# Order of two early loads: second weight unit and x tile of part 1

### Which function is being tuned?

```python
h = rms_norm(x, norm_mix[layer])
proj = h @ w_in[layer] + b_in[layer]
q_a, k_c, v_c, k_s, v_s, k_w, v_w, g_a, q_b, k_b, v_b = split_columns(proj)
...
x = x + jnp.concatenate([o_a, o_b], axis=-1) @ w_out[layer]
h = rms_norm(x, norm_ffn[layer])
x = x + (jax.nn.silu(h @ w_gate[layer]) * (h @ w_up[layer])) @ w_down[layer]
return rms_norm(x, norm_final)
```

### What was edited?

The list of loads starts with the first x tile, the first weights and now also the weights of unit 1; the x tile of part 1, which stood third, becomes fourth. Nothing else is edited.

```diff
-    first = [("x", 0), ("w", 0)]
+    first = [("x", 0), ("w", 0), ("w", 1)]
     return first + [load for load in loads if load not in first], used_at
```

### What did one profiled run look like?

How to read it: one execution, slowest core, us unless ns; L and a number is a source line. 1 busy time by engine, 2 the same in 40 slices (tenths; PEclk the granted TensorE clock), 3 DMA queues, 4 the chain that set the end, 5 groups by cost and what they waited for, 6 DMA issues and landing times.

```text
span 664.4 us, 6114 instructions; the slowest of 8 cores (656.4 to 664.4 us)
## 1 busy us (share of the span) xinstructions
PE 525.4 (79%) x2528; PEld 254.4 (38%) x2528; DVE 137.6 (21%) x277; ACT 119.6 (18%) x235; POOL 14.5 (2%) x28
## 2 busy tenths in 40 slices
PE   3799999999997799999998666666666666665663
PEld 2678886866686335543332111111111111111111
DVE  2665642165312734420000000000000000000002
ACT  4444231211224635421000000000000100000001
POOL 0000000000202300000000000000000000000000
PEclk9899999999999699999999999999999999999999
DMA  7999976688999999699999999999999999999991
GB/s 207 341 322 270 246 229 196 222 270 239 296 334 336 345 306 312 237 312 345 342 340 342 321 344 334 351 341 334 346 342 339 340 343 336 342 338 341 346 337 74
DMA packets 31960, 203.32 MB, mean 306 GB/s; under 512 B 3595, under 2 KB 4875, under 8 KB 9788
## 3 DMA queue, kind: packets, MB, share of 16 engines
q1 hardware_dynamic: 29756, 199.99, 90.3%
q10 hardware_dynamic: 2176, 2.94, 2.2%
HBM read 202.34 MB, written 2.67 MB: 309 GB/s over the span
## 4 chain that ended last, share of the span: by engine, by line
DMA 50%; PE 45%; POOL 1%; DVE 1%; ACT 1%; issue 0%; SPq 0%; DVEq 0%
PE bank L1108 43%; DMA raw_prob<-w_ff 10%; DMA raw<-w_ff 10%; DMA raw_x<-w_down 5%; DMA raw<-w_down 5%; DMA raw_block<-w_down 5%; DMA raw_prob<-w_down 5%; DMA raw_kv_c<-w_down 5%; DMA bias<-bias_scratch 2%; DMA raw<-w_kv 2%; PE bank L1254 2%; POOL bias L653 1%; DMA raw<-x_t 1%; ACT prob L708 0%; DVE w_lo L882 0%
## 5 line engine op out<-in xcount | busy, mean ns | idle before, releaser
L1108 PE MATMUL bank<-x_lo,w_hi 128*128 128x512 f32 (+1 forms) x224 | 86.5, 386 | 13.7 <-DVE w_lo L916 10.4
L1108 PE MATMUL bank<-raw,x_g 128*64 128x512 f32 x320 | 74.6, 600 | 25.9 <-DMA raw<-w_ff 25.9
L1108 PE MATMUL bank<-x_hi,w_lo 128*128 128x512 f32 (+1 forms) x224 | 84.9, 379 | 0.0
L1108 PE MATMUL bank<-x_hi,w_hi 128*128 128x512 f32 (+1 forms) x224 | 84.7, 378 | 0.0
L1108 PE MATMUL bank<-raw,h_act 128*64 128x512 f32 x160 | 38.7, 605 | 23.1 <-DMA raw<-w_down 23.1
L1108 PEld LDWEIGHTS bank<-x_lo,w_hi 128*128 128x128 f32 x224 | 43.1, 192 | 26.2 <-DVE w_lo L916 10.9
L1080 DVE TENSOR_TENSOR h_act<-silu,bank 128x256 f32<-128x256 f32 x11 | 4.6, 421 | 223.1 <-ACT silu L846 223.1
L1108 PEld LDWEIGHTS bank<-raw,x_g 128*64 128x64 f32 x320 | 20.8, 136 | 76.1 <-DMA raw<-w_ff 43.7
L1108 PEld LDWEIGHTS bank<-x_hi,w_lo 128*128 128x128 f32 x224 | 43.1, 192 | 7.9 <-issue 0.2
L1108 PEld LDWEIGHTS bank<-x_hi,w_hi 128*128 128x128 f32 x224 | 42.9, 192 | 8.0
L882 DVE TENSOR_TENSOR w_lo<-raw,w_hi 128x1536 fp32r<-128x1536 f32 (+1 forms) x14 | 23.5, 1681 | 53.0 <-ACT w_hi L671 53.0
(11 more groups left out here) (184 smaller groups left out, 505.0 us busy)
## 6 DMA issues: line engine op xcount, KB each, us to landing
raw<-w_ff SPq DMA_DIRECT2D x40, 1024.0 KB, 33.5
raw<-w_down SPq DMA_DIRECT2D x20, 1024.0 KB, 33.9
raw<-w_q SPq DMA_DIRECT2D x14, 1024.0 KB, 11.9
raw_prob<-w_ff SPq DMA_DIRECT2D x13, 1024.0 KB, 33.5
raw<-w_out SPq DMA_DIRECT2D x10, 1024.0 KB, 16.9
raw<-w_kv SPq DMA_DIRECT2D x12, 768.0 KB, 15.2
raw_v<-w_ff SPq DMA_DIRECT2D x8, 1024.0 KB, 30.0
raw_x<-w_ff SPq DMA_DIRECT2D x8, 1024.0 KB, 32.2
```

Source lines behind the costliest of these rows:

```text
L1108: return nc.tensor.matmul(dst, lhs, rhs, start=start, stop=stop, skip_group_check=True)
```

### What were the times without the change?

| | before |
|---|---|
| time, median of 3 runs | 665.25 us (664.06 to 684.31) |
| profiled execution, its own time | 666.2 us |
| its span, slowest core (of 656.4 to 664.4 us) | 664.4 us |
| TensorE busy | 525.4 us, 79% |
| VectorE, ScalarE busy | 137.6 us, 119.6 us |
| DMA, mean over the span | 306 GB/s, 203.32 MB |
| chain that ended last | DMA 50%, TensorE 45% |

### What happened to the run time?

Change in run time: -0.52%.

| | before | changed |
|---|---|---|
| time, median of 20 runs each | 667.62 us (663.19 to 705.47) | 662.15 us (660.60 to 703.17) |
| ratio to before | | 0.9948, 95% interval 0.9934 to 0.9963 |
| profiled execution, its own time | 666.2 us | 665.0 us |
| span of its slowest core | 664.4 us | 663.2 us |

The ratio is 3.5 us less (2.5 to 4.4). Both medians hold runs in which cores of one die showed a lower clock and took longer; every ratio, every mean over cores and every mean span here is taken without such runs and such cores. The spans of single executions differ by more than the change is worth (the changed kernel's slowest core from 660.6 to 665.0 us), so spans of two profiles say little here. The start of the kernel says it plainly.

The account below looks back on a forecast made before the run. The prediction took the start as bound by arrival of first tiles, then TensorE alone carrying the chain for 122 us. From 665.25 us it took 3 to 3.5 us, nearly all the early gain: 662.0 us, range 659.8 to 665.2.

Parts of the forecast that it names:

- the sum behind it: Whole kernel: 665.25 us less 3 to 3.5 us, nearly all of the early gain, gives 662.0 us.
- The landing of the weights: Kernel start: weights of the second unit, issued before the x tile, land near 17.5 us instead of about 21.0 us.
- The wait of 3.30 us: Before the second unit: TensorE's idle 3.30 us go, as the low part is done near 21.1 us.
- The return: Before the third unit: its weights still arrive at about 27.3 us, so 1.5 us of waiting comes back.
- The gain of the early stretch: First units on TensorE: net gain between 1.8 and 3.3 us, likeliest 3.
- a longer second unit: Behind the old wait: first matmul took 0.79 us, so the old second unit ran longer than 7.9 us.
- Nearly all of it was to reach the end: After the early units: TensorE alone carries the chain for 122 us, so nearly all of the gain reaches the end.
- Full carry: From early units to the end: every later stage starts as TensorE frees places, so time moves by the same shift.
- The rival on the slower side: Third unit: x tile 2.6 us later makes TensorE wait longer than was saved, about 667 us; no separate chance given.

### Why the prediction held, and which step of it missed

The main cause: TensorE stood idle for 3.31 us (mean of the cores) because the weights of unit 1, the second unit, were queued behind an x tile needed later, and in that wait, or on one core 0.5 us behind it, its clock fell on six of eight cores. With the weights issued first the waits shrank to 0.81 us, the clock stayed at 1.00, and the work behind began 4.4 us earlier; the kernel became 3.5 us faster (ratio 0.9948, 0.9934 to 0.9963). With the new order kept, but the weights of unit 1 not split before the x tile had landed, TensorE waited 3.37 us again and the ratio was 1.0000 (0.9983 to 1.0017): without the shorter wait nothing of the gain is left.

Point by point:

- The forecast was 662.0 us (659.8 to 665.2), and the median is 662.15 us. The time held; the sum behind it did not hold in every term. That the two agree to 0.15 us is chance: the sum started from 665.25 us, the median of three runs, and the median of 20 runs of the same kernel is 667.62 us. The ratio, 3.5 us less, is the fairer measure of the forecast gain of 3 to 3.5 us.
- The landing of the weights was to come 3.5 us earlier, worked out from the size of the x tile in front. ScalarE, which waits for that landing, started on them 3.34 us earlier in the mean (21.88 to 18.54 us). This step was right.
- The wait of 3.30 us was to vanish in front of unit 1 and 1.5 us of waiting to come back in front of unit 2, the third unit, so that at least 1.8 us stayed gained. In the mean 0.38 us stayed in front of unit 1 and 0.43 us came in front of unit 2. The return was sized too large: between the two units TensorE computes the bias tables, six matmuls of 1.57 us together, which the forecast had left out, and the 36 matmuls of unit 1 took 8.4 us (22.01 to 30.39 us on core 7) instead of the 7.9 us of the forecast, whose 0.22 us each was a mean that holds shorter matmuls too. What is left of both waits together is 0.81 us, so the waiting saved is 2.5 us.
- The gain of the early stretch was put between 1.8 and 3.3 us, likeliest 3. This is the step that failed: it is 4.4 us. The first matmul after the old wait was seen to take 0.79 us, and from it a longer second unit was read, but as a gain inside the 3.3 us rather than on top. The matmuls at the lower clock were a term of their own: 1.7 us in the mean, up to 2.85 us on one core (124.02 less 121.17 us for the same 556 matmuls behind the wait). With the old load order and the wait filled by 12 spare matmuls, the clock stayed up, the work behind those 556 matmuls started 1.84 us earlier and the ratio was 0.9983 (0.9964 to 1.0002). The sum then took off 3 to 3.5 us, which goes beyond its own upper bound of 3.3 us.
- Nearly all of it was to reach the end, since later loads are issued as TensorE frees places. The bias load did start earlier, at 193.57 us instead of 196.69 us on the slowest cores of the two profiles. With TensorE held back by 40 spare matmuls (9.23 us) in the changed kernel, its work at about 145 us began 8.07 us later and the time rose by 7.3 us (about 5 to 9). Of the 4.4 us of the change, 3.5 us (2.5 to 4.4) show in the time. About half of the missing 0.9 us is gone before the feed-forward network: its first matmul, which reads raw_v and x_g, started at 288.22 us instead of 292.17 us in the mean of the cores, 3.95 us earlier. Whether the rest is lost in the feed-forward stream or is noise, these runs don't settle: with the wait put back, the cores were 0.19 us ahead of the kernel before at that matmul and 2.28 us ahead in the mean of their spans, though the times are the same. Full carry lies at the edge of the interval.
- The rival on the slower side was that the later x tile would make unit 2 wait longer than unit 1 had. The tile did land later (about 21.6 us on core 7, against 18.4 us on core 6 before), but the waits of units 1 and 2 together came to 1.6 us at most on any core.

So the total came out right partly by luck: the early gain was sized too small, and the end shows somewhat less than that gain.

### What carries over to other kernels?

Order a kernel's first loads by when TensorE needs what is made from them: a transfer in front of another delays it, here a megabyte by about 3.3 us, which is close to the 3.5 us that its size gave as an estimate. Cost a wait of TensorE as its idle time plus what the matmuls behind it take longer at the lower clock, and read the second from matmul durations or the granted clock, since a matmul at the lower clock counts as more busy time for the same work. To test such a gain, put the wait back with the new order kept, and fill the wait with spare matmuls with the old order kept: together they tell order, idle time and clock apart.

### What did the runs show of the hardware?

In the kernel before, the granted clock behind the wait was 0.50, the 1.2 GHz level (core 6, 24.5 to 27.0 us, windows view), and matmuls of 512 columns followed each other at about 0.43 us instead of 0.23. The Trainium skill ("TensorE: Matmul & The Clock Gate", section "What's actually happening") says that the throttled state is the default and that activity releases it. The trace agrees as to the release: the clock was back at 1.00 from 27.6 us on that core, after matmuls had run again from 24.40 us.

Not expected was how unevenly cores of one execution fared. In the kernel before, after an idle 2.9 us, core 4 lost its clock (123.93 us for the 556 matmuls) and core 1 did not (121.17 us); core 7 kept it after 2.5 us. With the wait put back under the new order, the two cores with the shortest waits, 2.6 and 2.7 us, kept the clock at 1.00, and the other six, with waits of 2.9 to 4.2 us, showed 0.69 to 0.84 in the mean of 24 to 35 us. The fall can come after the wait: core 2 of the kernel before had its matmuls running again from 23.81 us at a clock of 1.00, and the clock was 0.69 in the mean of 24.2 to 24.4 us and 0.50 from 25 to 26 us. The waits of the changed kernel, at most 1.1 us in front of units 1 and 2 and 1.8 us within unit 0 (core 0), cost no core its clock. So waits of the same length can cost two cores of a chip different times, and a mean over cores is needed to price them.
